# A short product ahead of each W chunk in TensorE's loops

## The chip, the cores and the metric

The kernel runs on one core of one Trainium2 chip. The metric is device time in microseconds. Three runs of the kernel before took 888.19, 888.19 and 890.52 us; their median is 888.19 us. One further run was profiled, and its rows are the ones that are read here.

## The reference

One layer of a streaming encoder on 512 tokens of 1024 features, in float32: a half-weighted SwiGLU feed-forward, a mixing layer (differential attention beside a recurrent branch), and a second half-weighted feed-forward.

```python
def swiglu_ffn(h, w_in, w_out):
    gu = h @ w_in
    g, u = jnp.split(gu, 2, axis=-1)
    return (jax.nn.silu(g) * u) @ w_out
...
    x = x + 0.5 * swiglu_ffn(rms_norm(x, ffn1_norm[l]), ffn1_w_in[l], ffn1_w_out[l])
    h = rms_norm(x, mix_norm[l])
    ...
    x = x + jnp.concatenate([y_attn, y_rnn], axis=-1) @ w_out_proj[l]
    x = x + 0.5 * swiglu_ffn(rms_norm(x, ffn2_norm[l]), ffn2_w_in[l], ffn2_w_out[l])
```

`w_in` is 1024 x 5632 and `w_out` 2816 x 1024. The change touches only the products with `w_in` in the two feed-forwards.

## The kernel before, in words

Everything is kept as features on partitions and tokens along the free axis. Each float32 operand is split into a high part and a low part of a rounded 4-byte form (F32R), and a product of two operands is three products on TensorE: high x high, high x low and low x high. `product` (L1641 to L1646) issues these three; L1644, L1645 and L1646 are therefore the lines of nearly all of TensorE's work. Each of the three is one weight load of 128 x 128 and one matrix product, of 512 or of 256 columns.

A feed-forward has 22 tiles of 128 hidden features (a gate and an up column block each), in two groups of 10 and 12. A chunk is the weights of one tile. The first chunks of a feed-forward are plain ("P": four in the first feed-forward, two in the second), with products of 512 columns. The others are "W" chunks: the 2 x 2 block product of (gate, up) weights with (even, odd) feature tiles and (first, second) half of the tokens is done with seven block products in place of eight, from sums of weight blocks (`ws_hi`, `w_hi` and their low parts, made by ACT, DVE and POOL for the chunk after) and sums of token blocks (`t_hi`, `t_lo`, made once). `seven_products` (L1712 to L1745) issues one W chunk: for each of seven operations `op` it waits for what that operation needs, and then runs four `product` calls of 256 columns into one of the three banks of the chunk's parity. That is 7 x 4 x 3 = 84 products a chunk. The first operation of a chunk (`op == 0`) waits for its summed weights (`s_low`) and for the results of two chunks earlier having been taken out of the banks (`post`), and starts its bank anew.

`ffn` (L1776 to L1796) sets the order in TensorE's instruction list: the plain chunks; then two W chunks that are written out; then a loop with two W chunks in its body for the rest of the first group; then the products with `w_out` (`out_group`, 512 columns); then a loop of six iterations of two W chunks for the second group; then the products with `w_out` again. So there are four stretches of W chunks, in order of time:

| stretch | feed-forward, group | W chunks | of them in a loop |
|---|---|---|---|
| 1 | first, 10 tiles | 6 | 4 (2 iterations of 2) |
| 2 | first, 12 tiles | 12 | 12 (6 of 2) |
| 3 | second, 10 tiles | 8 | 6 (3 of 2) |
| 4 | second, 12 tiles | 12 | 12 (6 of 2) |

The loop register `i` is handed to `seven_products` only inside the loops; the written-out chunks are called without it. `s` is the parity of the chunk, `k` its number in the feed-forward, and `IN_AT[1]` the number at which the second group begins. `part_bank(c, n)` is the first 256 columns of a bank, and `s_place(0, s)` the place of the first operation's weights.

Of the kernel before, what the change touches and what calls it, by code (L numbers as in the profile page):

```python
# [36 lines left out]
P = 128  # L37
# [35 lines left out]
HALF = SEQ // 2  # L73
# [4 lines left out]
IN_AT = (0, GROUP[0] + KT)  # L78
# [27 lines left out]
def wino_of(c):  # L106

    f = int(c >= C_IN2)
    return W_BASE[f] + tile_of(c - C_FFN[f]) - PLAIN[f]
# [28 lines left out]
def build(nc, xT, pos, cols_in, rows_in, bd_in, w_in1, w_out1a, w_out1b, w_rnn, w_qkv, w_proj, w_in2, w_out2a, w_out2b, out):  # L138
    stack = ExitStack()
    with stack:  # L140
# [28 lines left out]
        def region(name, shape, dt, at):  # L169
            return nc.alloc_sbuf_tensor_at(name, shape, dt, offset=at)  # L170
# [17 lines left out]
        t_hi = region("t_hi", [P, 2 * KT * SEQ], F32R, tile_at(T_HI_AT) + T_SHIFT)  # L188
# [8 lines left out]
        at = tile_at(ACT_AT)  # L197
# [7 lines left out]
        at = tile_at(8)  # L205
# [130 lines left out]
        MOVING = (T2, B11, T1, T3, B21, B22, T4)  # L336

        def s_place(op, s):

            at = {1: s * SLOT, 4: s * SLOT + BLOCK, 6: s * SLOT + 2 * BLOCK, 0: A_COLS, 5: SLOT + A_COLS, 2: 0, 3: BLOCK}[op]  # L340
            return (ws_hi, ws_lo, at) if op in (2, 3) else (w_hi, w_lo, at)
# [37 lines left out]
        def part_bank(c, n):  # L379

            return bank[3 * (c % 2) + n][:, 0:HALF]
# [43 lines left out]
        block = stack.enter_context(nc.Block())  # L425
# [130 lines left out]
        def _(act):  # L556
# [54 lines left out]
            def s_highs(c, op, last_user=None):  # L611

                w = wino_of(c)
                act.wait_ge(*{2: (s13_made, 2 * w + 1), 0: (s2_made, w + 1), 3: (s13_made, 2 * w + 2), 5: (s4_made, w + 1)}[op])
                if last_user is not None:
                    act.wait_ge(chunk_used, USED(last_user))
                elif w:
                    act.wait_ge(op_done, 6 * w - 6 + op + 1)
                hi, _, at = s_place(op, 0)
                act.activation(hi[:, at:at + BLOCK], s_sum(op), ACT.Copy).then_inc(s_high, 1)  # L620
# [1019 lines left out]
        def _(pe):  # L1640
            def product(dst, stat, mov, first, last, added=False):  # L1641

                (s_hi, s_lo), (m_hi, m_lo) = stat, mov
                pe.matmul(dst, s_hi, m_hi, start=first, stop=False, skip_group_check=added)  # L1644
                pe.matmul(dst, s_hi, m_lo, start=False, stop=False, skip_group_check=added)  # L1645
                return pe.matmul(dst, s_lo, m_hi, start=False, stop=last, skip_group_check=added)  # L1646
# [61 lines left out]
            def count(i, each, first):  # L1708

                return first if i is None else i * each + first  # L1710

            def seven_products(f, c, i=None):  # L1712

                s, w = c % 2, wino_of(c)
                k = c - C_FFN[f]
                for op in range(7):
                    if op in S_OPS:
                        pe.wait_ge(s_low, count(i, 8, 4 * w + S_OPS.index(op) + 1))
                    if op == 0:
                        if k < PLAIN[f] + 2:  # L1720
                            pe.wait_ge(prod_made, FT * f + k - PLAIN[f] + 1 - f)
                        else:
                            pe.wait_ge(post, count(i, 10, 5 * w - 5))
                    if op == 2 and k < PLAIN[f] + 2:
                        if f == 0:
                            pe.wait_ge(g_scaled, k - 1)
                        else:
                            pe.wait_ge(root_made, 3)
                    if op == 1:
                        pe.wait_ge(high_made, count(i, 4, 2 * c + 2))  # L1730
                        pe.wait_ge(a11_landed[s], count(i, 16, 16 * (w // 2 + 1)))
                    if op == 4:
                        pe.wait_ge(rest_landed[s], count(i, 16, 16 * (w // 2 + 1)))
                    if op in (3, 4):
                        pe.wait_ge(copied, count(i, 4, 2 * w + op - 2))
                    if op in (5, 6):
                        pe.wait_ge(post, count(i, 10, 5 * w + op - 4))
                    dst = part_bank(c, (1, 0, 2, 1, 0, 2, 1)[op])
                    w_h, w_l, at = s_place(op, s)
                    for p in range(KT // 2):  # L1740
                        part = slice(at + p * P, at + (p + 1) * P)
                        block = slice((p * 8 + MOVING[op]) * HALF, (p * 8 + MOVING[op] + 1) * HALF)
                        mm = product(dst, (w_h[:, part], w_l[:, part]), (t_hi[:, block], t_lo[:, block]),
                                     op < 3 and p == 0, p == KT // 2 - 1, op >= 3)
                    mm.then_inc(chunk_used if op == 6 else op_done, 1)  # L1745
# [30 lines left out]
            def ffn(f):  # L1776
                c0 = C_FFN[f]
                first_plain(f)
                if f == 0:
                    plain(f, c0 + 1, lambda: sum_squares(1))  # L1780
                else:
                    plain(f, c0 + 1)
                for k in range(2, PLAIN[f]):
                    plain(f, c0 + k)
                for s in range(2):
                    seven_products(f, c0 + PLAIN[f] + s)
                with pe.Fori(0, (GROUP[0] - PLAIN[f]) // 2 - 1) as i:
                    for s in range(2):
                        seven_products(f, c0 + PLAIN[f] + 2 + s, i)
                out_group(f, 0)  # L1790
                with pe.Fori(0, GROUP[1] // 2) as i:
                    for s in range(2):
                        seven_products(f, c0 + IN_AT[1] + s, i)
                out_group(f, 1)
                if f == 1:
                    last_tiles()  # L1796
# [247 lines left out]
```

## Time and profile before

| | us |
|---|---|
| three runs | 888.19, 888.19, 890.52 |
| the profiled run | 888.08 |
| its span, from the first to the last instruction | 886.3 |
| TensorE busy | 880.4 (99%) |
| VectorE (DVE) busy | 673.5 (76%) |
| ScalarE (ACT) busy | 492.3 (56%) |
| GpSimd (POOL) busy | 73.0 (8%) |

A matrix product's record lasts from its start until its last result is out, so records of products that follow each other overlap, and the sum of the records of a line is more than the time that TensorE spent on it. What a product costs is the distance from its start to the start of the next one. PEld are the weight loads, which run beside the product before them. In the views, PE without "ld" is the matrix products.

### The profile page before, as it was taken

To read this page: it belongs to the slowest core of one execution; us is meant where nothing else is said; L and a number is where in the kernel's file an instruction comes from. 1 tells how busy PE (TensorE), PEld (TensorE's weight loads), DVE (VectorE), ACT (ScalarE), POOL (GpSimd) and SP (SyncE) were. 2 spreads that over 40 slices of the span, in tenths; PEclk is the share of its full clock that TensorE was granted. 3 is DMA by queue.
4 is the path that set the end of the run, shared out by engine and by line. 5 is a ranking of instruction groups with operands and counts; after the bars stand their busy time and mean duration, and the time that the engine had idled before them with its cause. 6 is when DMAs were issued, how large, how long until landed. Compare 5 with 4: busy or idle time off the path is not lost.

```text
span 886.3 us, 14865 instructions
## 1 busy us (share of the span) xinstructions
PE 880.4 (99%) x5564; PEld 789.1 (89%) x5564; DVE 673.5 (76%) x1211; ACT 492.3 (56%) x832; POOL 73.0 (8%) x105
## 2 busy tenths in 40 slices
PE   8999999999999999999999999999999999999998
PEld 7899988999999888888887788999988999999887
DVE  6999763888886567876889889999744788887342
ACT  7877521676664334456657667777522567765120
POOL 0111000121110000000000000112000112110000
PEclk9999999999999999999999999999999999999999
DMA  7568523777674333322220123767533677775340
GB/s 260 169 167 193 133 89 113 197 186 186 173 195 123 105 107 131 113 78 95 95 96 1 48 96 92 174 172 213 122 119 106 166 193 189 187 178 143 107 130 36
DMA packets 28125, 121.37 MB, mean 137 GB/s; under 512 B 3376, under 2 KB 4016, under 8 KB 20784
## 3 DMA queue, kind: packets, MB, share of 16 engines
q1 hardware_dynamic: 16128, 87.79, 28.8%
q0 software_dynamic: 11664, 32.51, 19.9%
q10 hardware_dynamic: 288, 0.52, 0.2%
q8 instruction: 21, 0.34, 0.2%
q14 instruction: 24, 0.20, 0.1%
HBM read 86.74 MB, written 2.10 MB: 100 GB/s over the span
## 4 chain that ended last, share of the span: by engine, by line
PE 97%; DVE 1%; DMA 1%; ACT 0%; SPq 0%; issue 0%; ACTq 0%
PE bank L1644 32%; PE bank L1646 31%; PE bank L1645 31%; PE bank L1901 1%; PE bank L1924 1%; DMA raw<-w_in_dram 1%; PE bank L1914 0%; PE bank L1835 0%; DVE o L1608 0%; DVE w_lo L994 0%; ACT probs L939 0%; ACT sq L919 0%; PE bank L1659 0%; SPq L473 0%; DVE w_lo L1403 0%
## 5 line engine op out<-in xcount | busy, mean ns | idle before, releaser
L1644 PE MATMUL bank<-t_hi,w_hi 128*128 128x256 f32 (+1 forms) x856 | 250.7, 293 | 1.1 <-DVE w_lo L1403 0.9
L1646 PE MATMUL bank<-t_hi,w_lo 128*128 128x256 f32 (+1 forms) x856 | 249.7, 292 | 0.0
L1645 PE MATMUL bank<-t_lo,w_hi 128*128 128x256 f32 (+1 forms) x856 | 249.4, 291 | 0.0
L1644 PEld LDWEIGHTS bank<-t_hi,w_hi 128*128 128x128 f32 x856 | 160.7, 188 | 6.5 <-DVE w_lo L1403 1.4
L1646 PEld LDWEIGHTS bank<-t_hi,w_lo 128*128 128x128 f32 x856 | 161.0, 188 | 3.8
L1645 PEld LDWEIGHTS bank<-t_lo,w_hi 128*128 128x128 f32 x856 | 160.3, 187 | 4.1
L571 ACT ACTIVATE w_hi<-raw 128x1024 fp32r<-128x1024 f32 (+2 forms) x102 | 85.1, 882 | 127.5 <-PE bank L1646 127.5
L1644 PE MATMUL bank<-act_hi,w_hi 128*128 128x512 f32 (+1 forms) x364 | 139.2, 382 | 0.0
L1646 PE MATMUL bank<-act_hi,w_lo 128*128 128x512 f32 (+1 forms) x364 | 139.2, 382 | 0.0
L1645 PE MATMUL bank<-act_lo,w_hi 128*128 128x512 f32 (+1 forms) x364 | 139.1, 382 | 0.0
L994 DVE TENSOR_TENSOR w_lo<-raw,w_hi 128x1024 fp32r<-128x1024 f32 (+2 forms) x98 | 94.2, 1002 | 9.6 <-ACT w_hi L571 9.2
L1276 DVE SCALAR_TENSOR_TENSOR up_s<-bank,rstd 128x512 f32<-128x512 f32 x31 | 21.4, 691 | 96.4 <-PE bank L1646 96.4
L1644 PE MATMUL bank<-t_hi,ws_hi 128*128 128x256 f32 x304 | 85.1, 280 | 0.0
L1645 PE MATMUL bank<-t_lo,ws_hi 128*128 128x256 f32 x304 | 84.8, 279 | 0.0
L1646 PE MATMUL bank<-t_hi,ws_lo 128*128 128x256 f32 x304 | 84.7, 279 | 0.0
L1646 PEld LDWEIGHTS bank<-act_hi,w_lo 128*128 128x128 f32 x364 | 68.4, 188 | 13.2
L1645 PEld LDWEIGHTS bank<-act_lo,w_hi 128*128 128x128 f32 x364 | 68.4, 188 | 13.2
L1644 PEld LDWEIGHTS bank<-act_hi,w_hi 128*128 128x128 f32 x364 | 68.4, 188 | 13.2
L620 ACT ACTIVATE w_hi<-sums 128x512 fp32r<-128x512 f32 x76 | 47.8, 629 | 53.9 <-PE bank L1646 45.7
L521 POOL DMA_DIRECT2D w_lo<-raw x38 | 32.7, 860 | 419.1 <-ACT w_lo L595 419.1
L595 ACT ACTIVATE w_lo<-raw 128x1536 fp32r<-128x1536 f32 x38 | 56.3, 1480 | 10.9 <-PE bank L1646 10.9
L609 ACT ACTIVATE w_hi<-raw 128x768 fp32r<-128x768 f32 x76 | 59.7, 838 | 0.0
(235 smaller groups left out, 1609.6 us busy)
## 6 DMA issues: line engine op xcount, KB each, us to landing
raw<-w_in_dram SPq DMA_DIRECT2D x43, 1024.0 KB, 4.8
w_lo<-raw POOLq DMA_DIRECT2D x42, 512.0 KB, 5.5
w_lo<-raw POOLq DMA_DIRECT2D x38, 256.0 KB, 3.3
raw<-w_out1b_dram SPq DMA_DIRECT2D x8, 768.0 KB, 4.5
raw<-w_qkv_dram SPq DMA_DIRECT2D x6, 1024.0 KB, 4.8
raw<-w_out2b_dram SPq DMA_DIRECT2D x8, 768.0 KB, 4.4
raw<-w_out1a_dram SPq DMA_DIRECT2D x8, 640.0 KB, 3.8
raw<-w_out2a_dram SPq DMA_DIRECT2D x8, 640.0 KB, 3.9
```

Of the source, the lines that this page charges most:

```text
L521: pool.dma_start(w_lo[:, at:at + BLOCK].bitcast(F32), raw[:, at:at + BLOCK], accum_op=ALU.add).then_inc(a11_landed[c % 2], 16)
L571: act.activation(w_hi[:, part], raw[:, part], ACT.Copy).then_inc(high_made, 1)
L595: act.activation(w_lo[:, at:at + A_COLS], raw[:, at:at + A_COLS], ACT.Copy, scale=-1.0).then_inc(minus_made, 1)
L609: act.activation(w_hi[:, part], raw[:, part], ACT.Copy).then_inc(high_made, 1)
L620: act.activation(hi[:, at:at + BLOCK], s_sum(op), ACT.Copy).then_inc(s_high, 1)
L994: dve.tensor_tensor(w_lo[:, part], raw[:, part], w_hi[:, part].bitcast(F32), ALU.subtract).then_inc(low_made, 1)
L1276: dve.scalar_tensor_tensor(both(up_s, c), bank[OUT_BANK + s][:, :], 0.5, rstd[:, :], ALU.mult, ALU.mult).then_inc(y_taken, 1)
L1644: pe.matmul(dst, s_hi, m_hi, start=first, stop=False, skip_group_check=added)
L1645: pe.matmul(dst, s_hi, m_lo, start=False, stop=False, skip_group_check=added)
L1646: return pe.matmul(dst, s_lo, m_hi, start=False, stop=last, skip_group_check=added)
L1901: pe.matmul(b[:, 0:(qb + 1) * P], qT[rows_m, h * SEQ + qb * P:h * SEQ + (qb + 1) * P], kT[rows_m, h * SEQ:h * SEQ + (qb + 1) * P], start=T ...
L1924: mm = pe.matmul(bank[O_BANK][:, 0:P], aT[:, (u % 2) * SEQ + kt * P:(u % 2) * SEQ + (kt + 1) * P], v[:, kt * D_ATTN + h * V_DIM:kt * D_ATT ...
```

## The change

In `seven_products`, ahead of the first of the four `product` calls of the first operation, and only where a loop's register was handed in, a single product is issued: the first operation's weights (the high part of its first block) with the first `n` columns of that operation's token block, into the first `n` columns of the bank that the operation then starts anew. The product that follows overwrites what it wrote. `n` is 64 and 128 for the two chunks of an iteration in stretch 1, 32 and 192 in stretch 2, 16 and 224 in stretch 3, and 96 and 160 in stretch 4. The waits of the operation stand ahead of it.

```diff
+            SHORT = (((64, 128), (32, 192)), ((16, 224), (96, 160)))
+
+            def short_product(c, n):
+
+                w_h, _, at = s_place(0, c % 2)
+                block = MOVING[0] * HALF
+                pe.matmul(part_bank(c, 1)[:, 0:n], w_h[:, at:at + P], t_hi[:, block:block + n], start=True, stop=True)
+
             def seven_products(f, c, i=None):
 
                 s, w = c % 2, wino_of(c)
...
                     dst = part_bank(c, (1, 0, 2, 1, 0, 2, 1)[op])
+                    if op == 0 and i is not None:
+                        short_product(c, SHORT[f][k >= IN_AT[1]][s])
                     w_h, w_l, at = s_place(op, s)
```

## Rows read from the trace of the kernel before

**Rows 1.** the page's first lines: span, engines' busy time, granted clock in 40 slices
```profile
span 886.3 us, 14865 instructions
...
PE 880.4 (99%) x5564; PEld 789.1 (89%) x5564; DVE 673.5 (76%) x1211; ACT 492.3 (56%) x832; POOL 73.0 (8%) x105
...
PEclk9999999999999999999999999999999999999999
```

**Rows 2.** waits of TensorE: line, releaser, us in total, times, longest
```profile
PE bank L1801 <- POOL small L509: 1.2, 1, 1.2
PE bank L1644 <- DVE w_lo L1403: 0.9, 1, 0.9
```

**Rows 3.** windows over the W stretches: length, busy us (instructions) of engines, clock, DMA
```profile
52.03:109.14 57.11, 57.11 (x505) 57.11 (x504) 49.69 (x96) 37.94 (x63) 8.75 (x10) 1.00 0.65 166
163.57:282.29 118.72, 118.72 (x1009) 118.72 (x1008) 103.67 (x200) 78.03 (x127) 19.23 (x22) 1.00 0.70 176
564.29:644.11 79.82, 79.82 (x673) 79.46 (x672) 70.25 (x135) 52.65 (x87) 12.22 (x14) 1.00 0.66 167
698.55:817.28 118.73, 118.73 (x1010) 118.73 (x1009) 103.68 (x200) 78.04 (x127) 19.25 (x22) 1.00 0.70 178
```

**Rows 4.** timeline (start us, duration us), TensorE, first products of stretches 1 and 2
```profile
52.03 0.28 PE L1644 MATMUL bank<-t_hi,w_hi 128*128 128x256 f32 x1
52.14 0.28 PE L1645 MATMUL bank<-t_lo,w_hi 128*128 128x256 f32 x1
...
163.57 0.28 PE L1644 MATMUL bank<-t_hi,w_hi 128*128 128x256 f32 x1
163.69 0.28 PE L1645 MATMUL bank<-t_lo,w_hi 128*128 128x256 f32 x1
```

**Rows 5.** timeline, TensorE, first and last of five gaps in stretch 3
```profile
572.77 0.34 PE L1644 MATMUL bank<-t_hi,w_hi 128*128 128x256 f32 x1
572.95 0.28 PE L1645 MATMUL bank<-t_lo,w_hi 128*128 128x256 f32 x1
573.07 0.28 PE L1646 MATMUL bank<-t_hi,w_lo 128*128 128x256 f32 x1
...
593.12 0.39 PE L1644 MATMUL bank<-t_hi,w_hi 128*128 128x256 f32 x1
593.35 0.28 PE L1645 MATMUL bank<-t_lo,w_hi 128*128 128x256 f32 x1
593.47 0.28 PE L1646 MATMUL bank<-t_hi,w_lo 128*128 128x256 f32 x1
```

**Rows 6.** timeline, TensorE, the fourth gap
```profile
591.39 0.28 PE L1646 MATMUL bank<-t_hi,w_lo 128*128 128x256 f32 x1
591.59 0.39 PE L1644 MATMUL bank<-t_hi,w_hi 128*128 128x256 f32 x1
591.81 0.28 PE L1645 MATMUL bank<-t_lo,w_hi 128*128 128x256 f32 x1
591.93 0.28 PE L1646 MATMUL bank<-t_hi,w_lo 128*128 128x256 f32 x1
```

**Rows 7.** timeline, TensorE's weight loads at the fourth gap
```profile
591.59 0.19 PEld L1644 LDWEIGHTS bank<-t_hi,w_hi 128*128 128x128 f32 x1
591.69 0.19 PEld L1645 LDWEIGHTS bank<-t_lo,w_hi 128*128 128x128 f32 x1
591.81 0.19 PEld L1646 LDWEIGHTS bank<-t_hi,w_lo 128*128 128x128 f32 x1
```

**Rows 8.** chain of waits, two stretches: start us, us on it, line, products
```profile
452.12 1.75 PE bank L1835 x16
...
476.42 0.67 PE bank L1924 x6
477.09 0.44 PE bank L1914 x4
```

## The prediction

> **What bounds the kernel now.** I read the first two parts of the profile's page first. TensorE is busy for 880.4 us of a span of 886.3 us, no other engine is above 76%, and the granted clock stays at its upper level, 2.4 GHz, in every slice [rows 1]. The list of TensorE's waits then has five entries, 2.8 us in all, and none of them in a W chunk: the two largest, 1.2 and 0.9 us, lie at the start of the kernel [rows 2]. So whatever TensorE is given to do more, or does faster, shows in full in the time, and the question is what one product costs, start to start. An instruction's own duration does not tell that: the product at 52.03 us has a record of 0.28 us, and the next one starts 0.11 us after it [rows 4].
>
> The price start to start comes from the windows over the four W stretches [rows 3]. A W chunk is 7 operations x 4 pairs x 3 products = 84 products of 256 columns. Stretch 1 (6 chunks, 504 products) takes 57.11 us: 113.3 ns for each. Stretch 2 and stretch 4 (12 chunks, 1008 products) take 118.72 and 118.73 us: 117.8 ns for each. Stretch 3 (8 chunks, 672 products) takes 79.82 us: 118.8 ns, some gaps among it. The loops run the same products with the same tiles everywhere, at the same granted clock and with no wait on TensorE. So **two paces** exist, 113.3 and 117.8 ns, and a chunk at the quick one is 84 x 4.45 ns = 0.374 us shorter. The timelines show how each begins: TensorE passes from 512-column products into the 256-column ones without a wait, and the distance to the second product, 0.11 us at 52.03 and 0.12 at 163.57, is the pace of the whole stretch [rows 3, 4]. Nothing changes it afterwards, not even a gap: stretch 3 has five, and after the first of them (0.18 us before 572.95) as after the fourth and the last (before 591.59 and around 593.12) the products are 0.12 us apart again [rows 5, 6].
>
> The weight loads say why 256 columns is a close case. Each product has a load of its own, and it starts when the product before it starts: the load of the product at 591.93 stands at 591.81, with the product of 591.81 [rows 6, 7]. The product at 591.59 was recorded together with its own load; the next load stands at 591.69, about 0.10 us on, and the next product at 591.81, 0.12 us after that. The bare load thus costs about 0.10 us, and it hides only under a product that is at least as long.
>
> **The change part by part.** It removes and moves nothing. It adds one product, with its weight load, ahead of each chunk that is called with a loop's register: 2 iterations x 2 chunks in stretch 1, 6 x 2 in stretch 2, 3 x 2 in stretch 3 and 6 x 2 in stretch 4, **34 short products**. The two first chunks of stretches 1 and 3 stand outside the loops and get none.
>
> Their price. By columns alone the widths sum to 2 x (64 + 128) + 6 x (32 + 192) + 3 x (16 + 224) + 6 x (96 + 160) = 3984 columns; at 113.3 ns for 256 columns that is 1.76 us. But a short product is followed by one with a full 128x128 load, and that load can start only with the short product. The rows that show a run of such loads over products shorter than they are: 16 transposes of 128 columns in 1.75 us, 109 ns for each, and products of 128 columns, 6 in 0.67 us (112 ns) and 4 in 0.44 us (110 ns) [rows 8]. These are products in plain f32, not in the rounded form of the W chunks, but the loads have the same 128x128 4-byte weights, and the bare load at 591.59 is of the rounded form and has about the same length [rows 7]. All widths of the change are below 256, so I take 110 ns for every one of them, whatever its width: 34 x 0.110 = **3.74 us**. The low end is the columns' 1.76 us. The high end is a load that lies bare, because something about the short product keeps it from being issued early: the product at 591.59 stands 0.22 us ahead of the next one [rows 6], so 34 x 0.22 = 7.5 us. I take the middle value because it is the only one measured on a run of short products that follow each other without a wait.
>
> A rule of the Trainium skill speaks for the low end. TensorE: Matmul & The Clock Gate, section Back-to-back issue gap, gives an isolated gap of N / 2.4 + 2.5 ns; an estimate from it is 3984 / 2.4 + 34 x 2.5 ns = 1.75 us in place of 3.74 us. The same page, section Step-by-step: what each phase is for, says that loading the next weights takes no read bandwidth from the running product, which leaves no room for a second pace; the two paces of stretches 1 and 2 are against that [rows 3].
>
> The waits of the first operation stand ahead of the short product as they stood ahead of the first product, and it writes the same columns of the same bank, so no wait is added. Other engines only gain 0.11 us of slack in a chunk; DVE, the busiest of them, has 103.67 us of work in the 118.72 us of stretch 2 [rows 3]. It has 49.69 us in the 57.11 us of stretch 1 and still keeps TensorE fed there at the quick pace, so a quicker pace elsewhere would be covered too.
>
> What cannot be costed from an instruction's row is the **pace after it**. Each short product sets the rhythm anew, 34 times. The trace has nine such beginnings of 256-column products: four entries into a stretch, of which one found the quick pace, and the five gaps in stretch 3, none of which did. One in nine of 34 chunks is 3.8 quick chunks; of the same 34 chunks 4 are quick now (the loop of stretch 1). So on this record the quick chunks of stretch 1 are most likely lost (4 x 0.374 = 1.5 us) and about as many are found elsewhere: sum nil. Both ends: all 34 slow, +1.5 us; all 30 chunks of the loops of stretches 2 to 4 quick and stretch 1 kept, -30 x 0.374 = -11.2 us.
>
> Sum against the profiled execution, whose time is 888.08 us for the span of 886.3 us: 888.08 + 3.74 + 0.0 = **891.8 us**. The runs shown lie at 888.19, 888.19 and 890.52, so the profiled one stands for their median to 0.1 us. The third is 2.33 us longer, near the 6 x 0.374 = 2.24 us that a slow stretch 1 would cost; that would fit a pace that is drawn anew in each execution, though the runs cannot say it.
>
> **The rivals.** (A) The forecast: 110 ns for each, paces drawn as before. From 890.9 us (the quick stretch kept, and three chunks more) to 894.1 us (all slow, and 118 ns for each in place of 110, with half a microsecond of new gaps).
> (B) One of the two loops of 12 chunks, or as many in all, goes quick and stays so: 888.08 + 3.74 + 1.5 - 12 x 0.374 = 888.8 us, from 886 to 890.7. For it: within a stretch the widths repeat with each iteration, so that what one iteration finds the next may find again. Against it: none of five gaps found the quick pace.
> (C) The other side: a short product ends TensorE's rhythm in the same way each time, with the weight load as the last thing that is waited for, and this is what starts the quick pace. Then nearly every chunk of the loops is quick: 888.08 + 3.74 - 11.2 = 880.6 us. It decides from the point where more than 17 of the 30 slow chunks become quick (17 x 0.374 = 6.4 us, 3.74 us of it for the price and 2.66 us for 0.3%). For it: the quick pace of 113 ns is closer to the load's 109 to 112 ns than the slow one is. Against it: the bare load at 591.59 is such a beginning, and it led to 0.12 us [rows 6].
> (D) Short products cost their columns alone, and the paces stay as drawn: 888.08 + 1.76 = 889.8 us. Against it: 109 to 112 ns for products of 128 columns, twice what their share of 113.3 ns would be [rows 8]. The Trainium skill's gap rule comes to the same time by its own figures.
> (E) The loads of the short products lie bare: 888.08 + 7.5 = 895.6 us. Against it: TensorE's loops show loads issued one product ahead throughout [rows 7].
>
> **How the numbers follow.** About 0.3%, 2.66 us, is what a measurement of this kernel can tell from no change: faster is below 885.4, slower above 890.7. Chances: A 0.60, B 0.16, C 0.14, D 0.06, E 0.04. Faster takes C and the edge of B, 0.15; the same takes most of B, D and little of A, 0.21; slower takes A and E, 0.64. The range from 882.5 to 894.2 holds A, B, D and the upper half of C; it leaves out E and the rest of C, some 0.12 with A's tail. The likeliest case's own range is 890.9 to 894.1.
>
> **What would show it.** In the trace after, the short product's start and that of the next product stand about 0.11 us apart for all eight widths, 16 as well as 224; if the distance grows with the width, the load is not what sets it. The windows over the chunks then tell the pace of each: 9.52 us and a short product's 0.11 for a quick chunk, 9.89 and 0.11 for a slow one. I am wrong on the price if 34 of them sum to less than 3 or more than 4.5 us, and wrong on the paces if more than eight of the 34 chunks are quick. A wait on TensorE inside the loops would be a third thing that nothing here announces.

## The result, and the profile after

The changed kernel takes 893.57 us (median of 7 runs, 892.61 to 894.62); the kernel before, run again beside it, takes 890.35 us (median of 7, 888.19 to 890.92). The ratio is 1.0039, with a 95% interval from 1.0027 to 1.0051: slower by 3.2 us. The forecast was 891.8 us, slower.

The median of the kernel before is 2.2 us above the three runs' median of the start, because its runs lie at two levels: over all 25 of them on record, 7 took 888.2 to 888.8 us and 18 took 890.1 to 891.0 us; the profiled run of before was one of the first kind.

The windows over the four W stretches of the changed kernel, in the form of [rows 3] (length, then each engine's busy time and instructions):

```profile
51.89:111.69 59.80, 59.80 (x510) 59.80 (x508) 49.83 (x96) 37.92 (x63) 8.76 (x10) 1.00 0.63 160
166.12:285.81 119.69, 119.69 (x1022) 119.69 (x1021) 103.49 (x200) 78.05 (x127) 19.27 (x22) 1.00 0.69 175
567.88:648.26 80.38, 80.38 (x680) 80.14 (x678) 70.23 (x135) 52.66 (x87) 12.25 (x14) 1.00 0.66 167
702.70:822.77 120.07, 120.07 (x1021) 120.07 (x1020) 103.59 (x199) 78.08 (x127) 19.28 (x22) 1.00 0.69 175
```

Against [rows 3] these are 2.69, 0.97, 0.56 and 1.34 us longer, 5.56 us in all. The span went from 886.3 to 891.8 us, by 5.5 us, so the stretches hold the whole of it. TensorE is still at the upper clock (1.00 of it granted in all four windows) and waits no more than before; its waits come to 2.0 us against 2.8.

Single chunks tell what happened inside. Windows over the first two chunks of stretch 1 (no short product in either) and over the first two of stretch 2 (from the short product of one chunk to that of the next):

```profile
51.89:61.78 9.89, 9.89 (x85) 9.89 (x84) 8.73 (x17) 7.44 (x13) 1.75 (x2) 1.00 0.66 171
61.78:71.67 9.89, 9.89 (x86) 9.89 (x85) 8.80 (x18) 6.84 (x12) 1.75 (x2) 1.00 0.72 187
166.12:175.75 9.63, 9.63 (x86) 9.63 (x85) 9.17 (x19) 6.29 (x11) 1.75 (x2) 1.00 0.81 204
175.75:185.76 10.01, 10.01 (x88) 10.01 (x87) 8.88 (x18) 6.91 (x12) 1.75 (x2) 1.00 0.76 186
```

Stretch 1 runs at the slow pace from its first product, long before the first short product: this execution was of the other kind than the profiled one of before, and 6 x 0.374 = 2.24 us of the 5.5 are that and nothing that the change did. The first chunk of stretch 2, behind a short product of 32 columns, takes 9.52 us and 0.11, the quick pace; the chunk after it, behind 192 columns, takes 9.89 us and 0.12, the slow pace, which all others have too. One chunk of 34 is quick.

The timeline of TensorE around three short products (L1719), of 32, 192 and 224 columns:

```profile
166.12 0.18 PE L1719 MATMUL bank<-t_hi,w_hi 128*128 128x32 f32 x1
166.14 0.36 PE L1644 MATMUL bank<-t_hi,w_hi 128*128 128x256 f32 x1
166.34 0.28 PE L1645 MATMUL bank<-t_lo,w_hi 128*128 128x256 f32 x1
...
195.76 0.25 PE L1719 MATMUL bank<-t_hi,w_hi 128*128 128x192 f32 x1
195.85 0.30 PE L1644 MATMUL bank<-t_hi,w_hi 128*128 128x256 f32 x1
195.99 0.28 PE L1645 MATMUL bank<-t_lo,w_hi 128*128 128x256 f32 x1
...
618.24 0.27 PE L1719 MATMUL bank<-t_hi,w_hi 128*128 128x224 f32 x1
618.34 0.29 PE L1644 MATMUL bank<-t_hi,w_hi 128*128 128x256 f32 x1
618.47 0.28 PE L1645 MATMUL bank<-t_lo,w_hi 128*128 128x256 f32 x1
```

and of its weight loads around the first of them:

```profile
165.89 0.19 PEld L1719 LDWEIGHTS bank<-t_hi,w_hi 128*128 128x128 f32 x1
166.12 0.19 PEld L1644 LDWEIGHTS bank<-t_hi,w_hi 128*128 128x128 f32 x1
166.23 0.19 PEld L1645 LDWEIGHTS bank<-t_lo,w_hi 128*128 128x128 f32 x1
166.35 0.19 PEld L1646 LDWEIGHTS bank<-t_hi,w_lo 128*128 128x128 f32 x1
```

The product behind the short one is recorded as started when the short one's columns are through, 0.02, 0.09 and 0.10 us after it. But the product behind that one comes late: from the short product to the second one behind it, it is 0.22, 0.23 and 0.23 us for the three widths. One pace of that, 0.12 us, would have been there without the short product; 0.11 us is its price. The loads show where the time goes: the next product's load starts with the short product (166.12), and the load behind that starts only 0.11 us on (166.23), though the short product's columns were through at 166.14.

### The profile page after: what moved, and what is told of

It is laid out like the page before. It is cut to its first block, busy times and chain, and to the rows that moved or that the text cites. A ratio compares the mean times of both kernels' runs of the same rounds, so it can differ in the third digit from the quotient of the medians.

```text
span 891.8 us, 14933 instructions
## 1 busy us (share of the span) xinstructions
PE 886.6 (99%) x5598; PEld 795.7 (89%) x5598; DVE 673.2 (75%) x1211; ACT 492.2 (55%) x832; POOL 73.1 (8%) x105
## 4 chain that ended last, share of the span: by engine, by line
PE 97%; DVE 1%; DMA 1%; ACT 0%; SPq 0%; issue 0%; ACTq 0%
PE bank L1644 32%; PE bank L1645 31%; PE bank L1646 31%; PE bank L1912 1%; PE bank L1935 1%; DMA raw<-w_in_dram 1%; PE bank L1925 0%; PE bank L1846 0%; DVE o L1608 0%; DVE w_lo L994 0%; PE bank L1719 0%; ACT probs L939 0%; ACT sq L919 0%; PE bank L1659 0%; SPq L473 0%
```

## The experiments

**What is paid: the columns, the short product's own load, or the load behind it.**

First, all widths 16:

```diff
-            SHORT = (((64, 128), (32, 192)), ((16, 224), (96, 160)))
+            SHORT = (((16, 16), (16, 16)), ((16, 16), (16, 16)))
```

> All 34 short products have 16 columns. Load theory (the weight load of the product behind it is what is paid, whatever the width): short product, next product and the start of the one behind span about 229 ns, so each costs 111 ns over a slow pace of 118 ns, 34 x 0.111 = 3.8 us; the run is 3.0 to 4.0 us above the kernel before, like the change itself. Column theory (only columns and the 27 ns to the next start that the narrowest showed): 34 x 0.027 = 0.9 us. Pace: one or two chunks in 34 quick if it is drawn by chance; the same chunks in each iteration if the width decides.

Measured: 892.96 us against 890.50, ratio 1.0036 (1.0022 to 1.0050), as slow as the change with its 3984 columns, though these are 544. Stretches 2 and 4 have one quick chunk each, and the window over stretch 2 is

```profile
165.47:285.18 119.71, 119.71 (x1021) 119.70 (x1020) 103.52 (x200) 78.04 (x127) 19.23 (x22) 1.00 0.69 175
```

so that the price is (119.71 - 118.72 + 0.374) / 12 = 0.114 us for each of the 12. Columns alone are out. The time itself, 2.5 us above the kernel before, is less than the 3.0 to 4.0 us expected: in its profiled run four chunks were quick, two of them at the start of stretch 1, which is 1.5 us.

Second, the widths of the change, but each short product loads only 32 weight columns and fills 32 partitions:

```diff
-                pe.matmul(part_bank(c, 1)[:, 0:n], w_h[:, at:at + P], t_hi[:, block:block + n], start=True, stop=True)
+                pe.matmul(part_bank(c, 1)[0:32, 0:n], w_h[:, at:at + 32], t_hi[:, block:block + n], start=True, stop=True)
```

> The change with its widths, but each short product loads 32 weight columns in place of 128 and so fills 32 partitions. If the load of the product behind is what is paid, the price stays 111 ns each (3.8 us in 34) and the sum of the two intervals stays at 229 ns. If the short product's own load is paid, it falls towards a quarter of that, 28 ns each, 0.9 us in all.

Measured: 893.43 us in one run. The weight loads at the entry of stretch 4:

```profile
702.32 0.11 PEld L1719 LDWEIGHTS bank<-t_hi,w_hi 128*32 128x32 f32 x1
702.54 0.19 PEld L1644 LDWEIGHTS bank<-t_hi,w_hi 128*128 128x128 f32 x1
702.65 0.19 PEld L1645 LDWEIGHTS bank<-t_lo,w_hi 128*128 128x128 f32 x1
```

and the window over that stretch:

```profile
702.54:822.62 120.08, 120.08 (x1021) 119.97 (x1020) 103.63 (x200) 78.04 (x127) 19.25 (x22) 1.00 0.70 175
```

The short product's own load is a record of 0.11 us in place of 0.19, and the price stays: the load behind it takes the same 0.11 us, and the stretch is 120.08 us against 120.07 in the changed kernel. Its own load is hidden under the last product of the chunk before; what is left to be paid is the one behind it. No run gives the product behind a shorter load, so it is not shown that the 0.11 us go with that load's size; a fixed least distance between two loads would look the same.

The pace does change in this run. Windows over the first chunk of stretch 2 and over two chunks of stretch 3 that stand behind 224 columns:

```profile
166.37:176.38 10.01, 10.01 (x87) 10.00 (x86) 9.35 (x19) 6.36 (x11) 1.75 (x2) 1.00 0.75 196
598.83:608.47 9.64, 9.64 (x87) 9.63 (x85) 9.10 (x20) 6.85 (x11) 1.75 (x2) 1.00 0.81 205
638.48:648.11 9.63, 9.63 (x87) 9.63 (x85) 5.89 (x12) 3.00 (x7) 0.00 (x0) 1.00 0.27 82
```

The 32 columns that start the quick pace at the entry of stretch 2 in the changed kernel (9.63 us) start the slow one here, and behind 224 columns two of three chunks of stretch 3 are quick, each after a chunk that ran slow to within a product of its end. So the short product's own load most likely bears on the pace (one execution shows it), though not on the price.

Third, all widths 256, as long as the products of the chunk:

```diff
+            SHORT = (((256, 256), (256, 256)), ((256, 256), (256, 256)))
```

> All 34 added products have 256 columns, like those of the chunk. Load theory: the load behind them is now covered, each costs one product at the pace of its stretch, 34 x 0.118 = 4.0 us, only 0.2 us more than 16 columns do; column theory: 16 times the price of 16 columns. Pace: since an added product of full width is no disturbance, each stretch keeps the pace with which it was entered through all its chunks, and stretches 2 to 4 stay slow.

Measured: 892.31 us in one run. Two windows, over the last five chunks of stretch 3 and over stretch 4:

```profile
598.63:646.68 48.05, 48.05 (x426) 48.05 (x425) 42.00 (x84) 30.85 (x51) 7.01 (x8) 1.00 0.66 165
...
701.11:821.25 120.14, 120.14 (x1022) 120.14 (x1021) 103.64 (x200) 78.07 (x127) 19.28 (x22) 1.00 0.69 175
```

Stretch 4 gives (120.14 - 118.73) / 12 = 0.118 us for each, one product at the slow pace, and only 0.004 us more than 16 columns cost. The expectation on the pace held in stretches 1, 2 and 4 and missed in stretch 3: behind one of its gaps TensorE ran at the quick pace there, and the last five chunks with four added products between them take 48.05 us, which is 424 products of 113.3 ns. So a gap can find the quick pace after all (one in all128, below, did too), and an added product of full width does not end it.

**The pace: what starts it, what ends it.** No short products in the loops, one of 32 columns ahead of the loop of stretch 2 and one ahead of that of stretch 4:

```diff
+            ENTRY = ((0, 32), (0, 32))
+            def entry_product(f, g, c):
+                n, w = ENTRY[f][g], wino_of(c)
+                if n:
+                    pe.wait_ge(s_low, 4 * w + 1)
+                    pe.wait_ge(post, 5 * w - 5)
+                    w_h, _, at = s_place(0, c % 2)
+                    block = MOVING[0] * HALF
+                    pe.matmul(part_bank(c, 1)[:, 0:n], w_h[:, at:at + P], t_hi[:, block:block + n], start=True, stop=True)
...
                 out_group(f, 0)
+                entry_product(f, 1, c0 + IN_AT[1])
                 with pe.Fori(0, GROUP[1] // 2) as i:
```

> Only two short products, of 32 columns, each ahead of the loop of 12 W chunks (stretches 2 and 4), none in the loops. Theory that a pace holds until something disturbs it, and that 32 columns behind the 512-column rhythm start the quick one: stretch 2 at 113.3 ns throughout, 12 x 0.374 = 4.5 us less for 0.11 us, and stretch 4 the same since it is entered from the same rhythm: 8.8 us less in all, below both kernels. Rival, that the one quick chunk was a passing state or chance: both stretches stay at 117.8 ns and the time is 0.2 us above the kernel before.

Measured: 881.98 us against 890.50 us, ratio 0.9902 (0.9883 to 0.9922), 8.5 us less than the kernel before. Windows over the four stretches:

```profile
52.48:111.84 59.36, 59.36 (x506) 59.36 (x504) 49.90 (x96) 37.65 (x63) 8.74 (x10) 1.00 0.63 157
166.27:280.63 114.36, 114.36 (x1011) 114.35 (x1009) 103.50 (x200) 78.06 (x127) 19.25 (x22) 1.00 0.72 183
562.69:642.50 79.81, 79.81 (x673) 79.45 (x672) 70.16 (x135) 52.65 (x87) 12.22 (x14) 1.00 0.65 168
696.94:811.29 114.35, 114.35 (x1010) 114.35 (x1009) 103.52 (x200) 78.03 (x127) 19.25 (x22) 1.00 0.71 184
```

Stretches 2 and 4 are 4.36 and 4.38 us shorter than in [rows 3]: 12 x 0.374 = 4.49 less the one short product. The pace holds through all 12 chunks when nothing comes between them. This version beats both kernels. DVE's 103.5 us of work still fit into 114.36 us, and TensorE does not wait.

Then one short product at the entry of each stretch, with 32, 32, 32 and 64 columns, and with 128, 16, 128 and 128:

```diff
+            FIRST = (32, 32)
+            ENTRY = ((0, 32), (0, 64))
...
+                    if op == 0 and k == PLAIN[f] and FIRST[f]:
+                        block = MOVING[0] * HALF
+                        pe.matmul(dst[:, 0:FIRST[f]], w_h[:, at:at + P], t_hi[:, block:block + FIRST[f]], start=True, stop=True)
```

> One short product at the entry of each of the four stretches and none in the loops: 32 columns for stretches 1, 2 and 3, 64 for stretch 4. Theory that the width and the rhythm before the entry decide: stretch 2 quick as before (behind 512-column products 226.7 ns apart); stretch 4 tells whether 64 columns still do it. Stretches 1 and 3 are entered from 512-column products of another rhythm (228.9 ns): if that is what leaves stretch 1 to a draw, a short product there makes it quick in all executions or in none; quick gives 2.2 us less in most executions, about 879.7. Stretch 3 loses its pace at its gaps either way. If stretch 1 is still drawn, the times lie at two levels 2.2 us apart.

> The same with 128 columns at the entries of stretches 1, 3 and 4 and 16 at that of stretch 2. If only very short products start the quick pace behind the 512-column rhythm (16 and 32 did, 96 and 256 did not), stretch 2 is quick and stretch 4 slow, 4.4 us more than with both quick, about 886.5; if it is chance, stretch 4 is quick as often as not. Stretch 1: as in the other run, quick always, never or by draw.

Measured: 886.46 us (ratio 0.9952, 0.9936 to 0.9968) and 881.89 us (ratio 0.9905, 0.9885 to 0.9925). Windows over stretches 2 and 4, of the first and then of the second:

```profile
166.82:281.18 114.36, 114.36 (x1011) 114.36 (x1010) 103.48 (x200) 78.05 (x127) 19.25 (x22) 1.00 0.73 183
697.58:816.41 118.83, 118.83 (x1010) 118.83 (x1009) 103.62 (x200) 78.05 (x127) 19.26 (x22) 1.00 0.71 177
```

```profile
166.46:280.81 114.35, 114.35 (x1010) 114.35 (x1009) 103.48 (x200) 78.05 (x127) 19.24 (x22) 1.00 0.73 183
697.23:811.58 114.35, 114.35 (x1010) 114.35 (x1009) 103.49 (x200) 78.03 (x127) 19.25 (x22) 1.00 0.73 184
```

32 and 16 columns started the quick pace again, 64 did not, 128 did. My theory that only the shortest do it falls; the width decides in some other way. In stretches 1 and 3 neither 32 nor 128 gave a quick stretch in the profiled runs. The times of the first of the two still lie at two levels, 884.3 to 884.4 and 886.3 to 887.2 us, so with a short product ahead of it stretch 1 is most likely still drawn anew in each execution.

Last, all 34 with 128 columns and all 34 with 224:

```diff
+            SHORT = (((128, 128), (128, 128)), ((128, 128), (128, 128)))
```

> All 34 short products have 128 columns. Price: 34 x 0.111 = 3.8 us whatever the width (load theory). Pace: 128 columns behind the 512-column rhythm gave the quick pace for a whole stretch, so the first chunks of stretches 2 and 4 should be quick. Theory that any product shorter than its neighbours' loads ends the quick pace: the second chunk of each is slow (9.89 us), as behind 16 and 192 columns, and the rest stay slow. Rival, that some widths hand the quick pace on: the second and all later chunks stay at 9.52 us, 22 x 0.37 = 8.2 us less.

> All 34 short products have 224 columns. Price: load theory 34 x 0.111 = 3.8 us; columns 34 x 0.103 = 3.5 us. Pace: if the width alone decided, stretches 2 and 4 would show the same chunk by chunk as each other; if the rhythm before counts too, their first chunks can differ from the rest. By the record (one chunk or two in 34 quick) nearly all are slow; the short product that loads 32 weight columns left two of three chunks quick behind 224 columns in stretch 3, so this width is the likeliest to find the quick pace from the slow one.

Measured: 893.20 and 894.52 us, one run each. The first two chunks of stretch 2 and of stretch 4 with 128 columns (from short product to short product):

```profile
166.11:175.74 9.63, 9.63 (x86) 9.63 (x85) 9.16 (x18) 6.28 (x11) 1.75 (x2) 1.00 0.81 204
175.74:185.75 10.01, 10.01 (x87) 10.01 (x86) 8.88 (x18) 6.91 (x12) 1.75 (x2) 1.00 0.73 186
702.69:712.32 9.63, 9.63 (x86) 9.63 (x85) 9.17 (x19) 6.28 (x11) 1.75 (x2) 1.00 0.82 205
712.32:722.33 10.01, 10.01 (x87) 10.01 (x86) 8.88 (x18) 6.91 (x12) 1.76 (x2) 1.00 0.74 185
```

and stretch 4 with 224:

```profile
703.68:823.72 120.04, 120.04 (x1021) 120.03 (x1020) 103.58 (x200) 78.05 (x127) 19.29 (x22) 1.00 0.70 176
```

The same product of 128 columns that starts the quick pace at the entry ends it one chunk later. With 224 columns no chunk is quick, and the price is (120.04 - 118.73) / 12 = 0.109 us.

Over all these traces, for added products with a full load of 128 weight columns: behind the 512-column products of stretches 2 and 4, 16, 32 and 128 columns gave the quick pace in 10 entries of 10, and 64, 96, 224 and 256 the slow one in 6 of 6. A short product (16, 128 or 192 columns) behind products at the quick pace was followed by the slow pace in 7 cases of 7. A short product behind a chunk that ended slow was followed by the slow pace in all of 121 chunks. The run with 32 weight columns is the one that breaks two of these three counts, the first (32 columns, slow) and the last (224 columns, quick twice).

## Why the prediction was right, and where it was not

**The price was right, and the reason given is the one that the runs leave.** 0.110 us for each was forecast, and the runs give 0.109 to 0.118 for widths from 16 to 256; 34 of them, forecast at 3.74 us, measure 5.56 - 2.24 + 0.37 = 3.69 us in the profiles. It is not the columns (all16) nor the short product's own load (narrow); the distance from the load behind it to the next one was 0.11 us beside 16 columns as beside 224. That it goes with the size of that load is argued, not shown. The Trainium skill, TensorE: Matmul & The Clock Gate, section LDWEIGHTS (loading the stationary operand), puts a load at its columns over 1.2, an estimate of 107 ns for 128; the rows agree (0.11 us between the loads at 166.12 and 166.23). The Trainium skill's rule on gaps (the same page, section Back-to-back issue gap), by which I estimated 1.75 us for the 34, is for an isolated product, and the section says itself that at small N it leaves out the weight loads; 3.69 us were paid here.

**What I said would show it was wrong.** I wrote that the short product and the next one would stand 0.11 us apart at all widths, and that a distance growing with the width would speak against the load. The distance does grow, 0.02 to 0.10 us, and the load is still what is paid: it stands in the next distance. I had [rows 6, 7] in hand, where the product at 591.59 is recorded together with its own load and the wait shows only in the 0.22 us behind it, and did not draw from it that a product's recorded start says nothing of its weights.

**The starting point was off by 2.2 us.** "The profiled one stands for their median to 0.1 us" was true of three runs only. I named the third run's 2.33 us as what a slow stretch 1 would cost, and then set it aside; it is the commoner kind. That the slower level comes from a slow stretch 1 is likely, not shown, since only a run of the quicker level was profiled. From 890.35 us, with no quick chunks to lose and the one that was found, the sum is 890.35 + 3.74 - 0.37 = 893.7 us, against 893.57 measured; from 888.08 the forecast came to 891.8, and the range held both. The low end of case A was added up wrongly: with the quick stretch kept and three chunks more it is 890.7 us and not 890.9.

**The pace: the sum was near by luck, the reason fell.** I counted on one quick beginning in nine by chance, 3.8 of 34 chunks. One was quick, and independent draws are not how the loops go: behind a slow chunk a short product with a full load gave the slow pace 121 times in 121, and behind the 512-column products of stretches 2 and 4 entries of one width always went the same way, 16 in all. Two misses cancelled: about three quick chunks fewer were found than counted on (1.05 us more), and the four in stretch 1 that I counted as lost were most likely slow already in most executions (1.5 us less), so the term came to -0.37 us in place of nil. The quick chunks of stretch 1 would have been lost as forecast: where the stretch began quick (all16), the first short product ended that. Windows over its first three chunks:

```profile
51.97:61.49 9.52, 9.52 (x86) 9.52 (x84) 8.68 (x17) 7.39 (x13) 1.75 (x2) 1.00 0.69 181
61.49:71.01 9.52, 9.52 (x87) 9.52 (x85) 8.81 (x18) 6.86 (x12) 1.75 (x2) 1.00 0.78 194
71.01:81.02 10.01, 10.01 (x88) 10.01 (x87) 8.87 (x18) 6.89 (x12) 1.75 (x2) 1.00 0.71 185
```

**The rivals.** B (a long loop goes quick and stays so) and C (nearly all quick) fell with the same fact: a short product found the quick pace at the entry, and the next one, 84 products later, threw it away. The gain that C priced is there, 8.5 us of it, but for a short product outside the loop. D (columns alone) and E (bare loads of the short products) fell to all16 and narrow.

**What stays open.** Why 16, 32 and 128 columns start the quick pace and 64, 96, 224 and 256 do not (one to four entries of each), why 32 columns with a load of 32 do not either, and what differs in TensorE between the two paces, no run here tells. So it is open too whether a load takes read bandwidth from the running product, which I had read out of the two paces. Nor was it found what makes stretch 1 quick in some executions. The traces hold one pointer: where its first product came without a short one, it started 232 ns behind the last 512-column product in the two traces with a quick stretch 1 (before, all16), and 229, 230 or 233 ns behind it in the six with a slow one. The 512-column products ahead of it have two paces of their own, 228.9 ns in seven traces and 233.3 ns in three (entry32, first32, all224). Two quick cases are too few to call any of this the cause.

## What to carry to other kernels

A product shorter than the weight load of the one behind it cost 0.11 us here, the distance between two loads of 128 columns of 4-byte weights, however few columns it had; read such a price from the start of the second product behind it, or from the loads. Compare the pace (start to start) of equal loops across the trace before anything else: where the same products run at two paces, the slower loops have a gain that no wait shows. One disturbance can start the quicker pace and the next can end it, so put it ahead of a loop and not inside, and take the kernel's time from enough runs to see whether it has levels of its own.

## What was not expected of the hardware

256-column products of the rounded 4-byte form with a load each have two stable paces at the same granted clock, 113.3 and 117.8 ns, each kept over up to 1008 products, and one short product of 16, 32 or 128 columns, with a full load, ahead of them moves 12 chunks from one to the other: 118.72 to 114.36 us. With a slow stretch as with a quick one the engines beside it do the same work (DVE 103.67 and 103.50 us), and no wait of TensorE inside the stretches tells them apart.
